# Other first bytes for the weight units in their SBUF places

**Trace summary.** The page is one execution under the profiler, slowest core; times in us unless marked ns, Lnnn a source line. Parts: engine busy times, 40 slices in busy tenths (PEclk is TensorE's granted clock), DMA queues, the critical chain, the costliest instruction groups (busy, mean ns, idle before and its releaser), DMA issues.

```text
span 457.8 us, 8894 instructions
## 1 busy us (share of the span) xinstructions
PE 450.4 (98%) x3742; PEld 419.3 (92%) x3742; DVE 312.3 (68%) x416; ACT 246.7 (54%) x359; POOL 57.7 (13%) x76
## 2 busy tenths in 40 slices
PE   8999999999999999999999999999999999999994
PEld 7899998999789999999999888999999999888883
DVE  4676699999638767596559886876565565743532
ACT  6678487338476757544453463854445544443410
POOL 2721012566530100000000000000000000000000
PEclk9999999999999999999999999999999999999999
DMA  7998656544534454669766555655666576756202
GB/s 277 386 326 224 183 178 190 179 137 144 174 103 139 140 183 138 186 191 327 212 190 191 179 179 171 203 185 188 191 208 195 187 194 204 232 198 188 88 0 92
DMA packets 38615, 85.60 MB, mean 187 GB/s; under 512 B 3376, under 2 KB 4912, under 8 KB 38576
## 3 DMA queue, kind: packets, MB, share of 16 engines
q1 hardware_dynamic: 37856, 84.26, 58.3%
q10 hardware_dynamic: 720, 0.79, 0.5%
HBM read 83.79 MB, written 1.25 MB: 186 GB/s over the span
## 4 chain that ended last, share of the span: by engine, by line
PE 96%; DVE 1%; DMA 1%; ACT 1%; SPq 0%; issue 0%; DVEq 0%
PE bank L1485 58%; PE bank L1491 29%; PE bank L1658 1%; PE bank L1517 1%; DMA raw<-w_stream 1%; PE bank L1670 1%; PE bank L1698 1%; PE bank L1645 1%; PE bank L1625 1%; PE bank L1616 1%; DVE wl L861 1%; PE bank L1526 1%; PE bank L1562 0%; PE bank L1567 0%; PE bank L1564 0%; PE bank L1671 0%
## 5 line engine op out<-in xcount | busy, mean ns | idle before, releaser
L861 DVE TENSOR_TENSOR wl<-raw,wh 128x1024 fp32r<-128x1024 f32 (+1 forms) x150 | 186.0, 1270 | 32.0 <-ACT wh L537 31.9
L537 ACT ACTIVATE wh<-raw 128x1024 fp32r<-128x1024 f32 (+1 forms) x150 | 154.7, 1048 | 98.1 <-PE bank L1485 70.5
L1485 PE MATMUL bank<-hTh,wh 128*128 128x256 f32 x672 | 187.7, 279 | 0.0
L1485 PE MATMUL bank<-hTl,wh 128*128 128x256 f32 x672 | 185.7, 276 | 0.0
L1485 PE MATMUL bank<-hTh,wl 128*128 128x256 f32 x672 | 185.7, 276 | 0.0
L1485 PEld LDWEIGHTS bank<-hTh,wh 128*128 128x128 f32 x672 | 126.2, 188 | 1.1 <-issue 0.7
L1485 PEld LDWEIGHTS bank<-hTh,wl 128*128 128x128 f32 x672 | 126.2, 188 | 0.2
L1485 PEld LDWEIGHTS bank<-hTl,wh 128*128 128x128 f32 x672 | 126.1, 188 | 0.0
L1420 POOL TENSOR_TENSOR st<-st 128x1 f32<-128x1 f32 x4 | 2.2, 555 | 282.4 <-DVE st L1324 166.4
L1491 PE MATMUL bank<-wh,hTh 128*128 128x512 f32 (+1 forms) x88 | 34.3, 389 | 0.1
L1491 PE MATMUL bank<-wl,fTh 128*128 128x512 f32 x88 | 34.2, 389 | 0.0
(11 more groups left out here) (229 smaller groups left out, 557.8 us busy)
## 6 DMA issues: line engine op xcount, KB each, us to landing
raw<-w_stream SPq DMA_DIRECT2D x146, 512.0 KB, 4.0
raw<-w_stream SPq DMA_DIRECT2D x4, 328.0 KB, 7.1
x<-x_in SPq DMA_DIRECT2D x4, 256.0 KB, 4.6
raw<-w_stream SPq DMA_DIRECT2D x4, 256.0 KB, 4.7
bias<-bias_scratch SPq DMA_DIRECT2D x8, 128.0 KB, 5.8
x<-x_in SPq DMA_DIRECT2D x1, 1024.0 KB, 6.5
out<-mo SPq DMA_DIRECT2D x3, 256.0 KB, 2.1
post<-post_mix ACTq DMA_DIRECT2D x1, 512.0 KB, 8.3
```

What stands on the lines that cost most here:

```text
L537: did(act.activation(place(wh, u % SPLIT, u), place(raw, u % RING, u), ACT.Copy), high_done, u + 1 - EARLY)
L861: did(dve.tensor_tensor(place(wl, u % RING, u), place(raw, u % RING, u), place(wh, u % SPLIT, u).bitcast(F32), ALU.subtract), low_done, u ...
L1485: ins = pe.matmul(bank[bk][:, i * S:(i + 1) * S], w_[:, k, h * P:(h + 1) * P], x_[:, kt, :], start=first, stop=final, skip_group_check=True)
```

**Starting point.**

| what | value |
|---|---|
| time, median of 3 | 459.7 us |
| profiled execution, span | 457.8 us |
| PE busy / PEld busy | 450.4 us (98%) / 419.3 us (92%) |
| DVE busy / ACT busy | 312.3 us (68%) / 246.7 us (54%) |
| DMA queue 1, share of 16 engines | 58.3%, 84.26 MB |
| the chain that ended last | PE 96%, line 1485 58%, line 1491 29% |

**Reference program.**

```python
h = rms_norm(x, pre_mix_norm[l])
proj = h @ w_in[l]
...
merged = (g[:, :, 0] * (y_a @ w_branch_a[l]) + g[:, :, 1] * (y_b @ w_branch_b[l]) + g[:, :, 2] * (y_c @ w_branch_c[l]))
x = x + rms_norm(merged @ w_out[l], post_mix_norm[l])
h2 = rms_norm(x, pre_ffn_norm[l])
gate, up = jnp.split(h2 @ w_ffn_in[l], 2, axis=-1)
x = x + rms_norm((jax.nn.silu(gate) * up) @ w_ffn_out[l], post_ffn_norm[l])
```

**Patch.** The blocks of a table get a first element of their own in the place, the same one in `raw`, `wl` and `wh`. Elements are of 4 bytes. By-feature blocks that are not in the table stay at 0 (as `fg4`, `fu4`, all gates and branches), the others at 16. Sizes, order, waits and counts of instructions stay.

```diff
+BEGIN = {"hi": 0, "mv": 32, "hg": 48, "out0": 0, "out1": 0, "fgu": 24, "down0": 32, "down1": 8,
+         "fg0": 4, "fu0": 8, "fg1": 12, "fu1": 16, "fg2": 24, "fu2": 32, "fg3": 2, "fu3": 20}
...
         def halves_of(ring, i, u):
             w = UNITS[u][2]
-            if BLOCKS[UNITS[u][0]][0] in APART:
-                return ring[:, i].rearrange("p (k n) -> p k n", k=2)[:, :, 0:w]
-            return ring[:, i, START:START + 2 * w].rearrange("p (k n) -> p k n", k=2)
+            name = BLOCKS[UNITS[u][0]][0]
+            if name in APART:
+                a = BEGIN.get(name, 0)
+                return ring[:, i].rearrange("p (k n) -> p k n", k=2)[:, :, a:a + w]
+            a = BEGIN.get(name, START)
+            return ring[:, i, a:a + 2 * w].rearrange("p (k n) -> p k n", k=2)
 
         def place(ring, i, u):
-            if BLOCKS[UNITS[u][0]][0] in APART:
+            name = BLOCKS[UNITS[u][0]][0]
+            if name in APART:
                 return halves_of(ring, i, u)
-            return ring[:, i, START:START + 2 * UNITS[u][2]]
+            a = BEGIN.get(name, START)
+            return ring[:, i, a:a + 2 * UNITS[u][2]]
```

**After the run.** Run time went up by 1.3%.

The changed kernel takes 465.56 us (median of 4 runs, 465.50 to 465.65) against 459.61 us before: 5.95 us more, a ratio of 1.0128 with a 95% interval of 1.0116 to 1.0140. The profiled execution grows from a span of 457.8 us to 463.9 us.

The account below looks back on a forecast made before the run. The prediction took TensorE to bound the kernel, with both matmul distances unchanged. Nothing removed and nothing added to 459.7 us, less or plus the scatter of the runs, gave 459.6 us, with a range of 458.4 to 461.4 us.

Parts of the forecast that it names:

- a cost by columns and not by address: TensorE's matmul starts: 113.6 ns by-feature, 227 ns with 512 moving weight columns, twice for twice the columns; both expected to stay.
- the sum: Whole kernel: nothing removed, nothing added, 459.7 us less or plus the scatter of the runs; within 0.2% had chance 0.73.
- The rival on the slow side: Weight loads of `fg0` to `fu3` pay for a line more: 768 matmuls at 5 ns, 3.8 us, 463.5 us; slower chance 0.14.
- expected to gain 3 us if anything changed: Changed moving blocks: if byte 64 is a bad start, 552 matmuls give back some 3 us, 456.7 us; faster chance 0.13.
- TensorE set the end: TensorE bounds the kernel wherever the change acts: 98% busy, 96% of the chain that ended last, no idle among products.
- The other engines did have room: By-feature unit: VectorE 1.27 us, ScalarE 1.05 us against TensorE's 2.73 us; copies or transfers up to 1.5 times longer still fit.

**Why the prediction was wrong.**

**Where the time went.** The kernel got slower by 5.95 us because two reads of TensorE, the moving operand's and the stationary operand's, now lie badly to each other in SBUF. A matmul with 256 moving columns takes up to 119.5 ns from start to start where it took 113.3, one with 512 takes up to 233.4 where it took 226.7. With only `fg0` to `fu3` moved the kernel took 3.41 us more, with only the moving weights moved 2.27 us more.

**What shows that it is the relation.** With all tensors 64 bytes further up, no operand kept its first byte and the time was 459.7 us, ratio 0.9995. With only `hTh` and `hTl` 64 bytes up and no weight moved, the kernel took 472.05 us: the products with these activations went to 119.4 and 233.4 ns, and `out0`, `out1` and the down blocks, whose activations had not moved, kept 227.3 and 226.7 ns. The activations' own first byte is not the cause either: it was the same in both runs.

**The step that failed: "a cost by columns and not by address".** The prediction saw that a matmul with 512 moving columns takes twice the distance of one with 256, although one reads activations and the other weights from byte 64 of a place, and concluded that addresses don't matter. That was one observation at one relation each. Both kinds stood at the best place that the runs found: moving weights level with the activations modulo 256 bytes, stationary ones 64 bytes off (the first half of a unit below, the second above). Evenness over a whole trace says that a cost is the same everywhere. It doesn't say what it would be at an address that the trace doesn't have. All places are a multiple of 256 bytes apart, so modulo 256 bytes the 152 units showed just two first bytes. With that the sum, nothing added to 459.7 us, lacked the 5.95 us.

**The rival on the slow side had the right place and half the size.** It put 3.8 us on the weight loads of `fg0` to `fu3`, 768 matmuls at 5 ns, and these blocks alone took 3.41 us. Its reason was a line more to read for a start off a boundary. That is not what happens: `fu1` was moved by 64 bytes, rounder than any other stationary block but `fu2`, and is the slowest of all at 119.5 ns; `fu2` at 128 bytes is nearly free at 113.9 ns. It left out the moving weights, which the prediction expected to gain 3 us if anything changed; they lost 2.27 us, since element 16 was the only free place of those tried.

**What held.** TensorE set the end, so every nanosecond of its distances counted in full: 5.7 us in the trace, 5.95 us in the time of the kernel. The other engines did have room, and their copies didn't even lengthen (1049 and 1272 ns after, 1048 and 1270 before). Writes that start at no multiple of 64 bytes cost TensorE nothing that shows: `fu2` ran at 113.3 ns while VectorE and ScalarE wrote the units of `fg3` at element 2.

**Lines of 16 bytes, and what sets the spacing.** The Trainium skill, "SBUF — State Buffer", Specifications (TRN2), gives SBUF lines of 16 bytes and asks for two hits in a line for full bandwidth. Weights at elements 4, 8, 12 and 16 begin on such a line and are read in order, so by that rule they would be free; they took 117.9, 117.5, 118.5 and 119.5 ns, so the measurement decides and a start on such a line is not enough. The Trainium skill, "TensorE: Matmul & The Clock Gate", Back-to-back issue gap, says that in a stream of loads and matmuls the spacing is set by both operations. This trace agrees: moving only the stationary weights changed the spacing from 113.3 to 119.5 ns while the matmul and its 256 columns stayed.

**What stays open.** That the two reads collide in some bank of SBUF is the natural reading of a cost that depends on a difference of addresses and repeats after 256 bytes, but no run shows a bank, and no run tried a pitch of places that is no multiple of 256 bytes. With only the high halves of the stationary weights moved, the cost was 4.4 ns a matmul, in keeping with two badly placed loads of three, but spread over all three; so it isn't settled which load meets which matmul. Nor is it known why, with the stationary weights at element 6, the second half of a unit, 88 bytes above the activations, ran at 114 ns, while second halves at 80 and 96 bytes took 119.0 and 118.1 ns.

**What to carry to other kernels.**

Where TensorE is the bound and the matmul distance is even, the place of the stationary operand against the moving one in SBUF is a parameter worth 3% (226.7 against 233.4 ns, moving weights) to 5% (113.3 against 119.5 ns, stationary weights) of the matmuls concerned. With a pitch of ring places that is a multiple of 256 bytes, as here, all places stand alike (another pitch was not tried). Here stationary weights did best 64 or 192 bytes off the moving activations, moving weights level with the stationary activations. An edit that looks harmless, 64 bytes more between the weights and the activations, cost 12.3 us of 459.7, while 64 bytes more ahead of both cost nothing. So after any change of the allocation compare the count of matmuls in a stretch of fixed length, since the busy share stays at 100%.

**What was not expected of the hardware.**

- 64 bytes between two operands that never overlap change TensorE's pace by 6.2 ns a matmul with 256 moving columns and by 6.6 ns with 512, at a full granted clock.
- The slow pace can outlive its cause. `fg4`, whose weights stayed at element 0, had distances of 116 to 123 ns for its first 18 matmuls after `fu3` and only then fell back to 113.3 ns (114.2 ns over the block, against 113.3 in `fu4`); `fu2` had 115 to 119 ns for its first 13 after `fg2`. When the activations alone were moved, the first branch behind the slowed gates showed the same (114.2 ns, the next one 113.4). It isn't always so: with another table of first elements, `branch20` at element 32 ran at 113.3 ns from its first matmul, right behind `branch10` at 119.4 ns. What decides it stays open. Some of it is there without any bad place: in the kernel before, the first five distances of `down0` are 228 to 236 ns, and only then 226 to 227.
- The rule isn't the same for the two kinds: 64 bytes off is free for stationary weights and costs 2 ns (64 above) or 6.6 ns (64 below) for moving ones; level is free for moving weights and, with 128 bytes, the worst place for stationary ones (119.5 ns).
